# A hybrid decoder layer on eight cores: first loads in one order, retention's weights later, queries ahead, samples' masked keys a step earlier, values behind keys

## What was changed

Seven things are written differently.

- The meta rows go to a buffer of their own, Xm, so tiles 1 to 4 are loaded without a wait. Tile 5 is loaded when block 1 of the convolution's weights has landed, tile 6 when two thirds of block 2 have, tile 7 when block 3 has.
- All four blocks of the convolution's weights come in thirds, twelve loads in all. The first is issued when tile 1 has landed, the others behind the powers of tiles 1 to 4 and at item 1.
- Tile 4 is squared and scaled before item 0, and transposed between item 0's c and b.
- The columns 528 to 1040 are worked as eight items of 256 in place of four of 512, so there are 28 items; FRONT and BACK are set anew.
- Retention's weights are issued at item 16, which works the columns from 1040 on; before, that was at item 8, from column 528 on.
- The queries of steps 2 and 3 are projected one step ahead, between the transposes and the scores of steps 1 and 2, and the normed rows of step 1 are transposed in step 3.
- The samples' values stand behind the next step's keys on TensorE, with VectorE's sums likewise, and GpSimd masks the samples' keys one step earlier.

The diff, without the new semaphores' names, renumbered waits of `pool_head` and the use of `x_row` in `scale1`:

```diff
@@ -28,8 +28,11 @@
+Q_EARLY = (2, 3)
+
 CONV = [(cc, c0, c1, off) for cc in range(4) for (c0, c1, off) in ((0, 264, 2), (264, 528, 266))]
-CONV += [(cc, c0, c0 + 512, 2) for c0 in (528, 1040) for cc in range(4)]
+CONV += [(cc, c0, c0 + 256, off) for (c0, off) in ((528, 2), (784, 258)) for cc in range(4)]
+CONV += [(cc, 1040, 1552, 2) for cc in range(4)]
@@ -54,10 +57,10 @@
-CARRIED = [k for k, x in enumerate(CONV) if x[2] != 264]
+CARRIED = [k for k, x in enumerate(CONV) if x[2] not in (264, 784)]
 NCAR = len(CARRIED)
 NC_EARLY = 5
-FRONT = {1: 5, 2: 6, 4: 7, 5: 8, 6: 9, 7: 10, 8: 11, 9: 12, 10: 13, 11: 14, 12: 15, 13: 16, 14: 17}
+FRONT = {4: 5, 5: 6, 7: 7, 8: 8, 9: 9, 10: 10, 11: 11, 12: 12, 13: 13, 14: 14, 15: 15, 18: 16, 19: 17}
 BACK = {k + 1: t for k, t in FRONT.items()}
...
@@ -263,6 +267,9 @@
     R2.back()
+
+    Xm = R2.f32(D + 1)
+    R2.back()
     WRET = R2.bf(8 * 2048).rearrange("p (k n) -> p k n", k=8)
@@ -364,8 +371,15 @@
+        def x_row(t):
+
+            return Xm[:rows(t), :] if t == 0 else X[:rows(t), t % 4, :]
+
         def x_loaded(w, L):
-            w.wait_ge("d_x%d" % (L % 4), 16 * (L // 4 + 1))
+            if L == 0:
+                w.wait_ge("d_xm", 16)
+            else:
+                w.wait_ge("d_x%d" % (L % 4), 16 * ((L - 1) // 4 + 1))
@@ -395,15 +409,22 @@
-            for t in range(18):
-                if t >= 4:
-                    if t - 4 < NC_EARLY:
-                        w.wait_ge("dve_xs1", t - 4 + 1)
-                    else:
-                        w.wait_ge("act_xs1", t - 4 - NC_EARLY + 1)
-                if t == 3:
-                    w.wait_ge("d_x2", 16)
+            e.dma_start(out=Xm[:NMETA, 0:D], in_=meta).then_inc(S["d_xm"], 16)
+            for t in range(1, 18):
+                if 5 <= t < 4 + NC_EARLY:
+                    w.wait_ge("dve_xs1", t - 4 + 1)
+                elif t > 4:
+                    w.wait_ge("act_xs1", t - 4 - NC_EARLY + 1)
+
+                if t == 5:
+                    w.wait_ge("d_cw1b", 16)
+                elif t == 6:
+                    w.wait_ge("d_cw2c", 16)
+                elif t == 7:
+                    w.wait_ge("d_cw3b", 16)
                 load_x(t, x_rows(t), rows(t))
+                if t == 1:
+                    e.dma_start(out=idf[:, :], in_=ident_d).then_inc(S["d_idf"], 16)
                 if t == 12:
...
@@ -496,34 +517,39 @@
-            def load_cw(cc):
-                e.dma_start(out=CW[:, cc, :, :, :].rearrange("p b k n -> p (b k n)"), in_=cwb[cc]).then_inc(
-                    S["d_cw%d" % cc], 16)
-
-            def load_cw0(br, name):
-                e.dma_start(out=CW[:, 0, br, :, :].rearrange("p k n -> p (k n)"),
-                            in_=cwb[0][:, 1024 * br:1024 * br + 1024]).then_inc(S["d_cw0" + name], 16)
-
-            load_cw0(2, "h")
+            def load_cw(cc, br, name):
+                e.dma_start(out=CW[:, cc, br, :, :].rearrange("p k n -> p (k n)"),
+                            in_=cwb[cc][:, 1024 * br:1024 * br + 1024]).then_inc(S["d_cw%d%s" % (cc, name)], 16)
+
             e.memset(X[:, :, D:D + 1], (D * EPS) ** 0.5).then_inc(S["pool_head"], 1)
+            e.memset(Xm[:, D:D + 1], (D * EPS) ** 0.5).then_inc(S["pool_head"], 1)
             e.memset(neghalf[:, :], -0.5).then_inc(S["pool_head"], 1)
...
             rsqrt1(0)
+            w.wait_ge("d_x1", 16)
+            load_cw(0, 2, "h")
             rsqrt1(1)
-            load_cw0(1, "c")
-            load_cw0(0, "b")
+            load_cw(0, 1, "c")
             rsqrt1(2)
-            load_cw(1)
+            load_cw(0, 0, "b")
+            load_cw(1, 2, "h")
+            load_cw(1, 1, "c")
             rsqrt1(3)
+            load_cw(1, 0, "b")
+            load_cw(2, 2, "h")
             rsqrt1(4)
-            load_cw(2)
+            load_cw(2, 1, "c")
+            load_cw(2, 0, "b")
             for k, (cc, c0, c1, off) in enumerate(CONV):
...
                 if k == 1:
-                    load_cw(3)
-                if k == 8:
+                    load_cw(3, 2, "h")
+                    load_cw(3, 1, "c")
+                    load_cw(3, 0, "b")
+                if k == 16:
+                    w.wait_ge("dve_xs1", 1)
                     e.dma_start(out=smP[:, :, :].rearrange("p c n -> p (c n)"), in_=smP_d).then_inc(S["d_smP"], 16)
@@ -607,8 +633,6 @@
                     state_decay(i - 1)
-                if 0 <= i - SIDX - 1 < 8:
-                    key_mask(i - SIDX - 1)
                 if 0 <= i - SIDX - 2 < 8:
@@ -617,6 +641,8 @@
                                     op=ALU.mult).then_inc(S["pool_qtm"], 1)
+                if 0 <= i - SIDX < 8:
+                    key_mask(i - SIDX)
                 if i == SIDX + 3:
@@ -696,19 +722,19 @@
                     project(0, 2, 2, "pe_v")
-                w.wait_ge("d_cw%d" % cc if cc else "d_cw0h", 16)
+                w.wait_ge("d_cw%dh" % cc, 16)
                 w.wait_ge("dve_mix" if k in SAMP else "act_hsb", conv_prev(k))
...
                     norm1_tr(3)
-                w.wait_ge("d_cw%d" % cc if cc else "d_cw0c", 16)
+                w.wait_ge("d_cw%dc" % cc, 16)
                 w.wait_ge("dve_u", conv_prev(k))
                 conv_product(k, 1, "pe_c")
-                w.wait_ge("d_cw%d" % cc if cc else "d_cw0b", 16)
+                if k == 0:
+                    norm1_tr(4)
+                w.wait_ge("d_cw%db" % cc, 16)
                 w.wait_ge("dve_mix", conv_prev(k))
                 conv_product(k, 0, "pe_b")
-                if k == 0:
-                    norm1_tr(4)
                 if k in BACK:
@@ -825,17 +851,23 @@
             for i in range(1, NORD):
-                w.wait_ge("dve_xa0", i - 3)
-                project(i, 0, 0, "pe_q")
-                if i >= 2:
+                if i not in Q_EARLY:
+                    w.wait_ge("dve_xa0", i - 3)
+                    project(i, 0, 0, "pe_q")
+                if i >= 2 and i - 1 != SIDX:
                     values(i - 1)
...
                     state_products(i - 1)
+                if i == 3:
+                    w.wait_ge("act_sg", 2)
+                    rows_tr(1)
                 w.wait_ge("dve_rk", i)
...
                 project(i, 1, 1, "pe_k")
+                if i - 1 == SIDX:
+                    values(SIDX)
                 w.wait_ge("dve_v", i)
@@ -844,6 +876,8 @@
                 w.wait_ge("dve_rq", i)
+                if i + 1 in Q_EARLY:
+                    project(i + 1, 0, 0, "pe_q")
                 if i >= 3:
@@ -856,7 +890,7 @@
                 w.wait_ge("act_sg", i)
-                if i >= 2:
+                if i >= 3:
                     rows_tr(i - 1)
@@ -932,21 +966,20 @@
             e.dma_start(out=par[:, :], in_=par_d).then_inc(S["d_par"], 16)
-            e.dma_start(out=idf[:, :], in_=ident_d).then_inc(S["d_idf"], 16)
...
                 x_loaded(w, t)
-                w.wait_ge("pool_head", 1)
+                w.wait_ge("pool_head", 2)
                 if t < NC_EARLY:
...
                     out = xs[:n, t % 2, 0:D + 1]
-                e.activation(out=out, in_=X[:n, t % 4, :], func=AF.Square,
+                e.activation(out=out, in_=x_row(t), func=AF.Square,
                              accum_out=stat[:n, t, 0:1]).then_inc(S["act_sq1"], 1)
-            for t in range(NC_EARLY - 1):
+            for t in range(NC_EARLY):
                 square1(t)
@@ -954,8 +987,6 @@
                 e.copy(out=hsb[:, k % 2, :N], in_=PB[bk][:, m0:m0 + N]).then_inc(S["act_hsb"], 1)
-                if k == 0:
-                    square1(NC_EARLY - 1)
                 if k in FRONT:
...
@@ -1153,10 +1184,11 @@
             scale1(1)
+            scale1(2)
             columns1(1)
-            scale1(2)
             columns1(2)
             scale1(3)
+            scale1(4)
             for k, (cc, c0, c1, off) in enumerate(CONV):
@@ -1164,9 +1196,11 @@
                     decayed_values(0)
+                if k == 0:
+                    columns1(3)
                 w.wait_ge("pe_c", k + 1)
                 w.wait_ge("act_hsb", k + 1)
-                w.wait_ge("pool_head", 1)
+                w.wait_ge("pool_head", 4)
                 w.wait_ge("pool_car", carries(k))
@@ -1176,8 +1210,6 @@
                 if k == 0:
-                    columns1(3)
-                    scale1(4)
                     columns1(4)
...
@@ -1269,9 +1301,11 @@
                 rope_q(i)
-                if i >= 2:
+                if i >= 2 and i - 1 != SIDX:
                     head_sums(i - 1)
                 rope_k(i)
+                if i - 1 == SIDX:
+                    head_sums(SIDX)
                 if i >= 2:
...
                 if i - 1 != SIDX:

```

More of the change, by code:

```diff
@@ L151 @@
 DMA_SEMS = (
-    "d_idf", "d_tabs", "d_par", "d_csi", "d_cs", "d_x0", "d_x1", "d_x2", "d_x3",
-    "d_cw0b", "d_cw0c", "d_cw0h", "d_cw1", "d_cw2", "d_cw3", "d_wret", "d_wout", "d_smP", "d_s0bf", "d_s00", "d_s01",
+    "d_idf", "d_tabs", "d_par", "d_csi", "d_cs", "d_xm", "d_x0", "d_x1", "d_x2", "d_x3",
```

(10 more changed lines are left out.)

1 line of the change is left out of this document (added).

## What the kernel has to compute

```python
xn = rmsnorm(x, norm1_g)                    # 16 meta tokens + 2048 tokens, or 4 tokens of a running sequence
b_gate, c_gate, h, q, k, v, g = split(xn @ w_in)          # seven blocks of 512 columns
u = c_gate * h
conv = sum(w_conv[j] * concat(conv_buf, u)[j:j + L] for j in range(3))
conv_out = b_gate * conv
q, k = rope(q), rope(k) * 64 ** -0.5                      # 8 heads of 64
for each chunk (16 meta tokens, then 16 chunks of 128):
    o = (q k^T * decay) v + (q * q_decay) S
    S = gamma ** L * S + (k * k_decay)^T v
o = (o - mean) * rsqrt(var + GN_EPS) * ret_norm_g
x = x + concat(conv_out, silu(g) * o) @ w_out
x = x + (silu(rmsnorm(x) @ w_gate) * (rmsnorm(x) @ w_up)) @ w_down
y = rmsnorm(x)
```

## Baseline

| | us |
|---|---|
| median of 3 runs | 851.82 |
| lowest and highest run | 849.38, 929.92 |
| profiled execution, its own time | 851.17 |
| its span, slowest core (core 4) | 849.6 |
| spans of the eight cores | 843.1 to 849.6 |
| TensorE busy on core 4 | 803.5 (95%) |
| VectorE, ScalarE, GpSimd busy | 370.0, 240.7, 193.8 |

### Its profile

One profiled execution on the slowest core, in us unless ns is written; L12 is line 12 of the kernel. 1 busy time (PEld: TensorE's weight loads), 2 busy tenths in 40 slices (PEclk: granted clock), 3 DMA queues, 4 the chain that ended last, 5 costly groups with the idle time before them and its releaser, 6 DMA issues.

```text
span 849.6 us, 13713 instructions; the slowest of 8 cores (843.1 to 849.6 us)
## 1 busy us (share of the span) xinstructions
PE 803.5 (95%) x4904; PEld 427.7 (50%) x4958; DVE 370.0 (44%) x573; ACT 240.7 (28%) x448; POOL 193.8 (23%) x232
## 2 busy tenths in 40 slices
PE   2799997999989999899999999999999999999996
PEld 1664444555555455455555555555555544444444
DVE  2576666777858787642212122121221222322232
ACT  2376422345433444432111111111111101111111
POOL 2131014445565868420000000000000000000000
PEclk9899999999999999999999999999999999999999
DMA  7979906122112553217252525231211012233211
GB/s 156 206 213 197 200 1 127 42 84 74 67 72 76 134 161 116 88 50 192 51 100 50 100 51 95 55 75 25 51 25 26 1 49 100 100 124 124 99 62 62
DMA packets 23218, 78.25 MB, mean 92 GB/s; under 512 B 2656, under 2 KB 4448, under 8 KB 22384
## 3 DMA queue, kind: packets, MB, share of 16 engines
q0 software_dynamic: 7664, 27.92, 19.1%
q1 hardware_dynamic: 15120, 49.24, 16.6%
q10 hardware_dynamic: 368, 0.21, 0.1%
HBM read 85.68 MB, written 19.60 MB: 124 GB/s over the span
## 4 chain that ended last, share of the span: by engine, by line
PE 83%; POOL 5%; issue 5%; DVE 3%; DMA 3%; ACT 0%; POOLq 0%; DVEq 0%; SPq 0%; ACTq 0%
PE pb L927 19%; PE pb L882 19%; PE pb L886 19%; PE pb L675 10%; PE pb L684 9%; PE pb L793 3%; DMA sb_X<-xp 3%; POOL sb_ht L589 2%; POOL sb_wd L583 1%; PE pb L667 1%; POOL sb_gst L575 1%; DVE sb_wd L1119 1%; PE pb L802 0%; DVE sb_X L1249 0%; POOL sb_wd L561 0%
## 5 line engine op out<-in xcount | busy, mean ns | idle before, releaser
L882 PE MATMUL pb<-sb_xt,sb_gu 128*128 128x422 bf16 (+1 forms) x880 | 176.9, 344 | 1.8 <-DVE sb_wd L1300 1.8
L886 PE MATMUL pb<-sb_xt,sb_gu 128*128 128x422 bf16 (+1 forms) x880 | 175.5, 342 | 0.0
L1308 DVE TENSOR_TENSOR sb_ht<-pb,sb_sgate 128x422 bf16<-128x422 f32 (+1 forms) x110 | 65.9, 599 | 249.2 <-PE pb L886 249.2
L927 PE MATMUL pb<-sb_wd,sb_ht 128*128 128x512 bf16 (+2 forms) x755 | 160.8, 373 | 0.8
L1049 ACT ACTIVATE sb_sgate<-pb 128x422 f32<-128x422 f32 (+1 forms) x110 | 57.5, 523 | 247.5 <-PE pb L882 247.4
L684 PE MATMUL pb<-sb_ht,sb_xt 128*128 128x512 bf16 (+2 forms) x544 | 125.9, 382 | 1.4 <-issue 0.3
L882 PEld LDWEIGHTS pb<-sb_xt,sb_gu 128*128 128x128 bf16 x880 | 85.6, 97 | 74.2 <-issue 3.1
L886 PEld LDWEIGHTS pb<-sb_xt,sb_gu 128*128 128x128 bf16 x880 | 85.5, 97 | 72.4 <-issue 0.4
L927 PEld LDWEIGHTS pb<-sb_wd,sb_ht 128*128 128x128 bf16 (+1 forms) x770 | 76.1, 99 | 85.7 <-issue 0.4
L675 PE MATMUL pb<-sb_xt,sb_wd 128*128 128x512 bf16 (+2 forms) x567 | 91.6, 320 | 3.7 <-DVE sb_xt L1109 3.1
L684 PEld LDWEIGHTS pb<-sb_ht,sb_xt 128*128 128x128 bf16 (+2 forms) x560 | 53.8, 99 | 59.9 <-issue 2.5
(11 more groups left out here) (111 smaller groups left out, 700.6 us busy)
## 6 DMA issues: line engine op xcount, KB each, us to landing
sb_X<-xp SPq DMA_DIRECT2D x32, 512.0 KB, 5.7
...
sb_ht<-wretb POOLq DMA_DIRECT2D x4, 1024.0 KB, 22.3
sb_wd<-cwb POOLq DMA_DIRECT2D x3, 768.0 KB, 10.8
...
```

The costliest lines, as they stand in the source:

```text
L882: ins = e.matmul(PB[bg][:, :c1 - c0], lhsT=GU[:, f % 3, kc, 0:128], rhs=XT[:, kc, 16 + c0:16 + c1], start=(kc == 0), stop=(kc == 7))
L886: ins = e.matmul(PB[bu][:, :c1 - c0], lhsT=GU[:, f % 3, kc, 128:256], rhs=XT[:, kc, 16 + c0:16 + c1], start=(kc == 0), stop=(kc == 7))
L927: ins = e.matmul(PB[bk][:n, 0:o1 - o0], lhsT=HT[:, f, mcol(t):mcol(t) + n], rhs=WD[:, f, o0:o1], start=(f == 0), stop=(f == NFF - 1))
L1308: e.tensor_tensor(out=HT[:, f, c0:c1], in0=PB[gu_banks(k)[1]][:, :c1 - c0], in1=sgate[:, k % 2, :c1 - c0], op=ALU.mult).then_inc(S["dve_ht ...
```

## Timing with the edit

The edit saved 1.7% of the run time.

The changed kernel takes **837.26 us** (median of four runs, 836.87 to 838.00) against 851.1 beside it: a ratio of 0.983, 95% interval 0.981 to 0.985, or 1.7% off. One of the four runs behind 851.1 was a slow execution, 929.92, such as this chip has now and then whatever the kernel, and does not count in the ratio; the other three took 849.38 to 851.82. By the two medians the difference is 13.8 us, and by the three alone 13.1. The forecast was 840.4 in a range of 833 to 848. The profiled execution took 836.87; core 0, the slowest, spans 835.2 of it.

The account below looks back on a forecast made before the run. TensorE was taken as the bound, busy 803.5 us, with 46 us idle and low-clock stretches to win. Item 1's start 22.3 + 820.7 + 1.5 + 2.4 - 1.3 - 2.2 - 4.6 + 1.57 = 840.4 us, range 833 to 848.

Parts of the forecast that it names:

- the likeliest case: Whole kernel: the forecast's own case, 836 to 844 us, given 59%.
- First loads: Start of the convolution: tile 4 lands at 16 us, item 1 starts at 22.3 on the slowest core.
- The remainder: Everything behind item 1: core 7's 820.7 us before the change, carried over and added to item 1's start.
- Weights just in time: Convolution's cast weights: last third of block 3 in by 37 us, item 6 wants it at 38.5; costed at nothing.
- GpSimd's issues: GpSimd's queue at the front: more load issues hold tile 4's power by at most 2 us, most likely by none.
- Items 8 to 15: Convolution: eight items of 256 columns run at ScalarE's pace; cost 1.5 us (0.3 to 2.5).
- Items 20 and 21: Convolution: they stand right behind the transposes whose columns they read and wait; cost 2.4 us.
- Retention's weights: Loads issued at item 16 in place of item 8: 2.4 us left before first use, so no wait.
- Masked keys: Samples' steps of retention: masking a step ahead removes seven waits of 5.3 us; gain 4.6 us (3 to 5.3).
- Values behind keys: Retention: the keys' projection fills the gap ahead of the masked queries; gain 2.2 us (1.5 to 3).
- Queries ahead: Retention's first steps: the keys' projection in step 2 comes earlier; gain 1.3 us (0.3 to 2.2).
- Slower: Rival, 3%: retention's weights late at the first projection of keys, 853 to 856 us.

Follow-up runs that it names:

- e6: Changed kernel with tile 4's load issued only when the first piece of the cast weights has landed: 845.4 us.
- e8: Changed kernel with products of zeros keeping TensorE busy ahead of item 0 and behind the first three blocks of transposes: 838.8 us.
- e9: Kernel of e5 with the products of zeros of e8, and tiles 5 and 6 squared at items 5 and 6: 834.35 us.
- e12: Changed kernel without the three waits on landed cast weights ahead of the loads of tiles 5, 6 and 7: 841.45 us.
- e5: Changed kernel with tiles 16 and 17 squared, scaled and transposed one item earlier, at items 17 and 18: 834.6 us.
- e10: Kernel of e5 with VectorE's masked scores of step 2 ahead of the normed rows of step 1: 832.5 us.
- e2: Changed kernel with only the masked keys put back behind the state decay of the next step: 842.4 us.
- e3: Changed kernel with only the samples' values and their sums put back ahead of the keys' projection: 841.0 us, a single run.
- e4: Changed kernel with no queries projected ahead and the first rows' transposes back at the end of step 2: 837.2 us.
- e1: Changed kernel with its three retention edits undone (masked keys, samples' values, queries ahead), leaving the front alone: 846.3 us.
- e7: Changed kernel with retention's four weight loads issued at item 8, as before the change: 861.7 us.

## Afterwards

### Why the prediction was right, and where it was not

The predicted time missed by 3.1 us (3.5 against the profiled execution), inside the likeliest case (836 to 844). Several of its steps missed. That item 1 started almost where it was forecast, 22.06 for 22.3, is luck, as two errors cancelled there; so the front's part of the sum was not earned.

**First loads: the landing was forecast too late by 3 us, and tile 4 is not what item 1 waits for.** Tile 4's square came at 13.1, not 16, near the lower end of 12.4: it goes ahead of nearly all casts. But item 1 did not follow 5.3 us behind it (18.4). It came at 22.06, my 22.3 by the balance of two errors: from 15.4 us on item 0's two products and two blocks of transposes run one behind the other at half rate, and VectorE's first u stands ahead of tile 4's multiply. e6 shows the slack, e8 the low rate: with TensorE busy beforehand item 1 starts 2 us earlier. The step of 5.3 us itself is about right where tile 4 does come last: 5.5 in e6.

**The remainder: 820.7 was the wrong row to carry over.** Behind item 1, core 0 now needs 835.2 - 22.06 = 813.1 us; the sum had 816.5. The 3.4 has two parts. From item 1 to the first projection core 7 took 87.6 us before and core 0 takes 89.5 now, 1.9 more where the forecast had 3.9 (1.5 + 2.4). Core 7's 48 products took 8.34 us, and take 13.66 x 48 / 120 = 5.5 now. These 2.7 to 2.9 us of low clock belonged to the front and fell away with it, and items 8 to 15, 20 and 21 took back 0.7. I read the row, and let it stand in the remainder. Retention gave the other 1.4: its stretch on core 7, the row carried over, was 238.6, and 229.1 is 9.5 less where the forecast had 8.1. What lies behind is 494.5 us on both.

**Weights just in time** held: no wait for weights at items 2, 4 and 6 on any core, and e8, e9 and e12 show how thin the cover is. Tile 5, which goes behind them, is as near: cores 5 and 6 waited 0.3 and 1.3 us for its scaled rows. The Trainium skill (DMA: Bandwidth & Descriptors, "Anatomy of one DMA") puts about 2 us fixed on each DMA; in single file that was 12 us for six more pieces, as an estimate. By that rule, the trace disagrees with the single file: the engines' price per MB did not rise with the pieces (casts 6.8 against 7.4 us, and 29.0 against 29.8 for all bytes of 0 to 31 us).

**GpSimd's issues** held tile 4's power by about 1.2 us (square done at 14.2, power at 15.41), where the forecast had at most 2 and most likely none, and cost nothing, as tile 4 had slack. The twelve issues took 0.535 to 1.02 us each, so the 12 us that the forecast's estimate had for five did not come.

**Items 8 to 15** went at ScalarE's pace, copies 3.29 us apart. On core 0 item 8 starts in the middle of the first of these rows, at about 42.2 us, and item 16 with the second:

```profile
39.50 5.48 PE L701 MATMUL pb<-sb_xt,sb_wd 128*128 128x264 bf16 x48
...
68.55 5.13 PE L701 MATMUL pb<-sb_xt,sb_wd 128*128 128x512 bf16 x23
```

That is 26.4 us (26.1 on six of the cores), against 24.3 for the same work before: 1.8 to 2.1, where the forecast had 1.5. **Items 20 and 21** waited 1.58 and 0.95 against 2.4 in all, and e5 gave it all back. **Retention's weights** landed 33.0 us on and nobody waited; that the later issue would be necessary, and by 24 us, stood nowhere in the forecast.

**Retention** gave 9.0 us where I had 8.1, out of three sizes that were all off and a part that was not in the forecast at all:

- Masked keys: 4.6 forecast, 5.1 by time (4.8 by the stretch). The last wait grew from 1.8 to 2.5, by the 0.7 forecast.
- Values behind keys: 2.2 forecast, 3.7 by one run, 3.0 by core 5's rows, 2.1 by the middle of the cores. The term of the clock, which I put at 0.5, measures 1.3 on the four cores where the clock fell and nothing on the others.
- Queries ahead: 1.3 forecast, **nothing** measured by time, 0.3 by the stretch. The step said that less work behind the late masked scores brings the keys' projection forward; the gap ahead of the values grew to 2.59 instead, and behind it the clock fell (24 products in 6.57 us on core 1, 5.34 on core 5; by the length of the stretch on seven of eight cores). The forecast named both and counted only half of the second. e10 shows what held the scores: VectorE's normed rows ahead of them, which wait for GpSimd's power.

The clean comparison is between cores whose clock stays up for the whole stretch: 227.4 us in the changed kernel, 232.3 in e2, 229.6 in e3, 227.8 in e4 and 235.0 in e1. So the three edits are worth 4.9, 2.2 and 0.3 one by one and 7.6 together. The other part of 9.0, the 1.6 between e1's 236.5 and the 238.1 of before, came without any edit in this stage. It is the clock. Stretches of core 1 (PE busy, PEld, DVE, ACT, POOL, granted clock, DMA share, GB/s), first before, then e1, both behind steps 2 and 3 and at the masked queries:

```profile
132.13:142.13 10.00, 7.07 (x59) 3.85 (x58) 6.94 (x12) 2.76 (x5) 6.01 (x5) 0.95 0.69 109
142.13:152.13 10.00, 10.00 (x50) 5.09 (x51) 5.44 (x10) 1.83 (x6) 2.25 (x2) 0.71 0.00 0
232.13:242.13 10.00, 7.71 (x106) 4.89 (x104) 7.55 (x10) 4.10 (x9) 6.37 (x4) 1.00 0.14 54
```

```profile
130.21:140.21 10.00, 7.06 (x59) 3.82 (x58) 6.94 (x12) 2.76 (x5) 6.02 (x5) 1.00 0.74 120
140.21:150.21 10.00, 10.00 (x68) 5.14 (x68) 6.84 (x12) 3.37 (x8) 4.98 (x4) 1.00 0.00 1
230.21:240.21 10.00, 7.89 (x92) 5.16 (x91) 5.99 (x8) 2.22 (x4) 3.32 (x4) 0.83 0.30 107
```

Before, the clock falls short of full by 0.05 and 0.29 in two stretches of ten us, 3.4 us of work lost, and by nothing at the masked queries. In e1 nothing is lost at the first place and 0.17 x 10 = 1.7 us at the second. All cores agree. Summed over such windows from the first projection to the first gate product, the shortfall is 3.4 to 3.7 us on all eight before (238.1 to 238.6), in e1 3.4 to 3.5 on the two cores of 237.9 and 238.2, 1.7 to 1.9 on the five of 236.5 to 236.7 and nothing on the one of 235.0, and in the changed kernel 1.7 on seven and nothing on core 5. The same gaps lower the clock in one execution and not in another; why, no run here tells.

**Slower** was given 3% by way of late weights. What did turn this change over was next to it: the same loads issued early (e7).
